# Pooling products one by one, and reciprocal roots on GpSimd

## The diff under test

Two parts. The order of the units: the four PM of block 0 stand one by one between the U units of block 1, those of block 1 between the last BP, BS and T1 units of block 0, and those of blocks 2 and 3 one after each of four UP units, where they stood as four in a row (block 0 after the second pair of gates, block 1 ahead of O, blocks 2 and 3 behind the 21st UP). The roots: all but those of the first two blocks' input norms are computed by GpSimd, as an add of the two halves where there are two, one operation that adds the epsilon and scales, and one power operation with the exponent -0.5 from a small constant tile. ScalarE's `root` and VectorE's `rstd_out` and `rstd_x1` go; VectorE waits for GpSimd's semaphores instead.

```diff
     for _kind in ("T1", "Q", "K", "V", "U"):
-        _add(_kind, _p, 4)
+        if _p and _kind == "U":
+            for _i in range(4):
+                UNITS.append(("U", _p, _i, 0))
+                UNITS.append(("PM", 0, _i, 0))
+        else:
+            _add(_kind, _p, 4)
 for _p in range(NP):
...
             UNITS.append(("GB", _p, _dc, 0))
-        if _p == 0 and _dc == 1:
-            _add("PM", 0, 4)
         if _dc:
...
                 UNITS.append((_kind, _p, _dc - 1, 0))
+                if _p == 0 and _dc >= 7:
+                    UNITS.append(("PM", 1, 2 * (_dc - 7) + _k, 0))
                 if _dc >= 7 and _p + 2 < NP:
                     UNITS.append(("T1", _p + 2, 2 * (_dc - 7) + _k, 0))
-    if _p == 0:
-        _add("PM", 1, 4)
     for _t in range(4):
...
         UNITS.append(("UP", _p, _f, 0))
-        if _f == 20 and _p + 2 < NP:
-            _add("PM", _p + 2, 4)
+        if 20 <= _f < 24 and _p + 2 < NP:
+            UNITS.append(("PM", _p + 2, _f - 20, 0))
     for _half in range(2):
...
         UH = sb("UH", [128, 64], F32)
-        ST = sb("ST", [128, 196], F32)
+        ST = sb("ST", [128, 192], F32)
         PZ = [es.enter_context(nc.psum_tensor("pz%d" % i, [128, 512], F32)) for i in range(3)]
...
             return ST[:, base + i:base + i + n]
-        MS1, MSO, MSP, MSX, MSA, MSB, R1, RO, RX, RD, VA, VB, T16, AV, EPC = 0, 16, 32, 48, 64, 80, 96, 112, 128, 144, 160, 164, 168, 184, 192
+        MS1, MSO, MSP, MSX, MSA, MSB, R1, RO, RX, RD, VA, VB, T16, NHF = 0, 16, 32, 48, 64, 80, 96, 112, 128, 144, 160, 164, 168, 184
...
         dfa, dfb, fin = sem("down_a"), sem("down_b"), sem("final")
-        rso, rsx, rsd, ac, epc = sem("root_out"), sem("root_x1"), sem("root_down"), sem("act_chain"), sem("eps")
+        rsn, rso, rsx, rsd, pc = sem("root_x"), sem("root_out"), sem("root_x1"), sem("root_down"), sem("pool_chain")
         qk_d, sg_d, rc_d, sc_d, su_d = sem("qk"), sem("sig"), sem("carry"), sem("scan"), sem("att")
...
+        def nroot(p, t):
+            return 2 * p + t // 2 + 1 if p < 2 else 4 * p - 3 + t
...
-            nch = 0
-            def chain(i):
-                nonlocal nch
-                nch += 1
-                i.then_inc(ac, 1)
-                e.wait_ge(ac, nch)
-            def root(key, out, i, ms, more, done):
-                e.wait_ge(sq, nsq[key])
-                v = st(ms, i)
-                if more is not None:
-                    v = st(AV, 0)
-                    chain(e.activation(v, st(ms, i), AF.Identity, bias=st(more, i)))
-                chain(e.activation(st(AV, 1), v, AF.Ln, bias=st(EPC, 0), scale=1.0 / 256))
-                e.activation(st(out, i), st(AV, 1), AF.Exp, scale=-0.5).then_inc(done, 1)
...
-            e.wait_ge(epc, 1)
             square_x(0)
...
                     if p >= 2 and a == 1:
-                        root(("p", 4 * p + j), RO, 4 * p + j, MSO, MSP, rso)
                         for t in {0: (), 1: (0,), 2: (1,), 3: (2, 3)}[j]:
                             square_x1(p, t)
-                            root(("x1", 4 * p + t), RX, 4 * p + t, MSX, None, rsx)
                 elif kind == "UP":
...
                     square(("db", 4 * p + a), bank(u), st(MSB, 4 * p + a), JK[:, 0:512])
-                    if p == NP - 1:
-                        root(("db", 4 * p + a), RD, 4 * p + a, MSA, MSB, rsd)
                 for k in range(SLOTS[n - 1] if n else 0, SLOTS[n]):
...
-            def rstd(out, i, n, ms, more=None):
-                if more is None:
-                    chain(e.tensor_scalar(out=st(VA, 0, n), in0=st(ms, i, n), scalar1=256 * EPS, scalar2=None, op0=ALU.add))
-                else:
-                    chain(e.scalar_tensor_tensor(out=st(VA, 0, n), in0=st(ms, i, n), scalar=256 * EPS, in1=st(more, i, n),
-                                                 op0=ALU.add, op1=ALU.add))
+            def rstd(out, i, n):
+                chain(e.tensor_scalar(out=st(VA, 0, n), in0=st(MS1, i, n), scalar1=256 * EPS, scalar2=None, op0=ALU.add))
                 rsqrt(st(VA, 0, n), st(out, i, n), st(VB, 0, n), n)
             def norm_x(i, stats):
-                e.wait_ge(sq, nsq[("x", i + stats - 1 if stats else i)])
-                if stats:
-                    rstd(R1, i, stats, MS1)
+                if i < 8:
+                    e.wait_ge(sq, nsq[("x", i + stats - 1 if stats else i)])
+                    if stats:
+                        rstd(R1, i, stats)
+                elif stats:
+                    e.wait_ge(rsn, i // 4 - 1)
                 if i % 4 >= 2:
...
                     e.wait_ge(xa, 4 * p + t - 1)
-                if p >= 2:
-                    e.wait_ge(rsx, 4 * (p - 2) + t + 1)
+                e.wait_ge(rsx, nroot(p, t))
                 e.scalar_tensor_tensor(out=h2(t), in0=x1(t), scalar=st(RX, 4 * p + t), in1=G3, op0=ALU.mult,
...
-            def rstd_out(p, t):
-                e.wait_ge(sq, nsq[("p", 4 * p + t + 1)])
-                rstd(RO, 4 * p + t, 2, MSO, MSP)
...
                 e.wait_ge(s_r[t], 16 * (p + 1))
-                if p >= 2:
-                    e.wait_ge(rso, 4 * (p - 2) + t + 1)
+                e.wait_ge(rso, nroot(p, t))
                 e.wait_ge(dv, VECS[("O", p, 1, t)])
...
-            def rstd_x1(p, t):
-                e.wait_ge(sq, nsq[("x1", 4 * p + t + 1)])
-                rstd(RX, 4 * p + t, 2, MSX)
...
                 if a % 2 == 0:
-                    e.wait_ge(sq, nsq[("db", i + 1)])
-                    rstd(RD, i, 2, MSA, MSB)
+                    e.wait_ge(rsd, 2 * p + a // 2 + 1)
                 e.scalar_tensor_tensor(out=HALF[a % 2], in0=HALF[a % 2], scalar=st(RD, i), in1=G4[:, 512:1024], op0=ALU.mult,
...
-            e.memset(st(EPC, 0), EPS).then_inc(epc, 1)
             e.wait_ge(s_gain[0], 16)
...
                     pooling(q, g, part)
-                for ago, b in ((1, UNITS[n - 1]), (2, UNITS[n - 2]), (3, UNITS[n - 3]), (7, UNITS[n - 7]), (8, UNITS[n - 8])):
+                for ago, b in ((2, UNITS[n - 2]), (3, UNITS[n - 3]), (8, UNITS[n - 8])):
                     if b[0] == "O" and b[1] < 2 and b[2] == 1 and b[3] % 2:
-                        if ago == 1:
-                            rstd_out(b[1], b[3] - 1)
-                        elif ago in (2, 3):
+                        if ago in (2, 3):
                             add_out(b[1], b[3] - 3 + ago)
-                        elif ago == 7:
-                            rstd_x1(b[1], b[3] - 1)
                         else:
...
                     i = 4 * p + a
-                    e.wait_ge(rsd, a + 1)
+                    e.wait_ge(rsd, 7 + a)
                     if a >= 2:
...
+            npc = 0
+            def chain(i):
+                nonlocal npc
+                npc += 1
+                i.then_inc(pc, 1)
+                e.wait_ge(pc, npc)
+            def root(key, out, i, n, ms, more, done):
+                e.wait_ge(sq, nsq[key])
+                v = st(ms, i, n)
+                if more is not None:
+                    v = st(out, i, n)
+                    chain(e.tensor_tensor(out=v, in0=st(ms, i, n), in1=st(more, i, n), op=ALU.add))
+                chain(e.tensor_scalar(out=st(out, i, n), in0=v, scalar1=256 * EPS, scalar2=1.0 / 256, op0=ALU.add, op1=ALU.mult))
+                e.tensor_tensor(out=st(out, i, n), in0=st(out, i, n), in1=st(NHF, 0, n), op=ALU.pow).then_inc(done, 1)
...
+            chain(e.memset(st(NHF, 0, 4), -0.5))
             for m, i in enumerate((1, 3, 5, 7)):
...
                 kind, p, a, j = u
+                for ago, b in ((1, UNITS[n - 1]), (7, UNITS[n - 7])):
+                    if b[0] == "O" and b[1] < 2 and b[2] == 1 and b[3] % 2:
+                        i = 4 * b[1] + b[3] - 1
+                        if ago == 1:
+                            root(("p", i + 1), RO, i, 2, MSO, MSP, rso)
+                        else:
+                            root(("x1", i + 1), RX, i, 2, MSX, None, rsx)
+                if kind == "BP" and a == 5 and p + 2 < NP:
+                    root(("x", 4 * p + 11), R1, 4 * p + 8, 4, MS1, None, rsn)
+                if kind == "O" and p >= 2 and a == 1:
+                    root(("p", 4 * p + j), RO, 4 * p + j, 1, MSO, MSP, rso)
+                    for t in {0: (), 1: (0,), 2: (1,), 3: (2, 3)}[j]:
+                        root(("x1", 4 * p + t), RX, 4 * p + t, 1, MSX, None, rsx)
                 if kind == "BS":
...
                 elif kind == "DN" and j == 7 and p == NP - 1:
+                    root(("db", 4 * p + a), RD, 4 * p + a, 1, MSA, MSB, rsd)
                     e.wait_ge(dv, VECS[u])
...
                     q, b = ENDS[n]
+                    if b % 2 == 0:
+                        root(("db", 4 * q + b + 1), RD, 4 * q + b, 2, MSA, MSB, rsd)
                     e.wait_ge(dfb, 4 * q + b + 1)
...
                 if u in CHUNK_OF and CHUNKS[CHUNK_OF[u]][1] == u:
```

## What the kernel has to compute

```python
def rmsnorm(x, gain):
    y = x * lax.rsqrt(jnp.mean(x * x, axis=-1, keepdims=True) + 1e-6)
    return y * gain

# x: (8, 2048, 1024)
h = rmsnorm(x, g_pre_mix)
u_pool, q, k, v = split(h @ w_in)                # 512 columns each
pooled = window_mean(u_pool) - u_pool            # 4 groups of 128 channels, windows 2, 4, 8, 16
y_pool = (pooled[g] @ w_pool_mix[g]) * pool_scale    # four 128x128 products, one for each group
y_pool = y_pool @ w_br_pool
y_sb = stick_breaking_attention(q, k, v) @ w_br_sb
gates = sigmoid(h @ w_gate + b_gate)
m = (g_pool * y_pool + g_sb * y_sb) @ w_out
x = x + rmsnorm(m, g_post_mix)
h2 = rmsnorm(x, g_pre_mlp)
x = x + rmsnorm(relu(h2 @ w_up) ** 2 @ w_down, g_post_mlp)
```

## Baseline

| what | before |
| --- | --- |
| median of 3 runs | 1175.47 us (1171.3 to 1187.86) |
| profiled execution, its own time | 1172.67 us |
| span of its slowest core | 1171.1 us |
| spans of the eight cores | 1161.0 to 1171.1 us |
| granted TensorE clock, by core | 0.955 to 0.962 |
| busy TensorE (matmul) | 1000.9 us, 85% |
| busy VectorE | 681.4 us, 58% |
| busy ScalarE | 593.7 us, 51% |
| busy GpSimd | 406.4 us, 35% |
| chain that ended last | PE 54%, DVE 16%, DMA 11%, issue 9%, ACT 6%, POOL 2% |

### Its profile

One profiled execution on the slowest core, in us unless ns is written; L12 is line 12 of the kernel. 1 busy time (PEld: TensorE's weight loads), 2 busy tenths in 40 slices (PEclk: granted clock), 3 DMA queues, 4 the chain that ended last, 5 costly groups with the idle time before them and its releaser, 6 DMA issues.

```text
span 1171.1 us, 20241 instructions; the slowest of 8 cores (1161.0 to 1171.1 us)
## 1 busy us (share of the span) xinstructions
PE 1000.9 (85%) x6241; PEld 474.6 (41%) x6352; DVE 681.4 (58%) x873; ACT 593.7 (51%) x1076; POOL 406.4 (35%) x431
## 2 busy tenths in 40 slices
PE   3787886989798787789989989996999979969996
PEld 1243333434344343344444444443444434434442
DVE  2276587849865466478797646755676563244301
ACT  3464654655555554446656545546665643263212
POOL 0034353233344456333333536650234463200003
PEclk9898998999899998899999989997999999979998
DMA  8903697778574837933847283562321414914441
GB/s 180 260 25 82 154 189 147 241 152 170 115 149 104 177 78 224 247 136 109 210 125 194 56 209 119 176 231 89 108 109 73 144 55 154 294 75 144 145 144 72
DMA packets 29864, 171.65 MB, mean 147 GB/s; under 512 B 4288, under 2 KB 4288, under 8 KB 16192
## 3 DMA queue, kind: packets, MB, share of 16 engines
q1 hardware_dynamic: 23184, 129.32, 32.6%
q0 software_dynamic: 6576, 41.03, 21.6%
HBM read 173.62 MB, written 37.75 MB: 180 GB/s over the span
## 4 chain that ended last, share of the span: by engine, by line
PE 54%; DVE 16%; DMA 11%; issue 9%; ACT 6%; POOL 2%; DVEq 1%; POOLq 0%; ACTq 0%; SPq 0%
PE pd L485 15%; PE pd L490 14%; DVE RR L744 6%; PE pd L467 6%; PE pt L438 4%; DMA WS<-w_down 3%; PE pd L480 3%; PE pd L456 3%; PE pd L475 3%; PE pz L412 3%; DMA WS<-w_gb 3%; DMA WS<-w_in 2%; PE po L425 2%; DMA ATB<-x 2%; PE pd L459 2%
## 5 line engine op out<-in xcount | busy, mean ns | idle before, releaser
L744 DVE TENSOR_TENSOR_SCAN RR<-pz,RR,MSK 128x512 f32<-128x512 f32 x192 | 235.6, 1269 | 108.9 <-ACT pz L542 104.9
L850 POOL TENSOR_TENSOR AA<-RR 128x1024 bf16<-128x1024 f32 (+3 forms) x160 | 267.6, 1673 | 6.1 <-POOL RR L837 1.5
L485 PE MATMUL pd<-H,WS 128*128 128x512 bf16 x996 | 232.0, 388 | 13.7 <-ACT H L571 6.4
L490 PE MATMUL pd<-WS,ATB 128*128 128x512 bf16 x988 | 231.7, 387 | 11.3 <-DMA WS<-w_down 9.3
L542 ACT ACTIVATE pz<-pz 128x512 f32<-128x512 f32 (+3 forms) x320 | 151.2, 513 | 121.3 <-PE pz L412 121.2
L485 PEld LDWEIGHTS pd<-H,WS 128*128 128x128 bf16 x1024 | 99.7, 100 | 129.6 <-issue 25.5
L549 ACT ACTIVATE AS<-pt 128x1024 bf16<-128x1024 bf16 (+3 forms) x160 | 143.7, 898 | 16.2 <-PE pt L438 15.7
L490 PEld LDWEIGHTS pd<-WS,ATB 128*128 128x128 bf16 x1024 | 99.2, 99 | 121.8 <-issue 18.9
L803 DVE TENSOR_TENSOR ATB<-pd,HB 128x512 bf16<-128x512 f32 x128 | 87.1, 686 | 99.3 <-ACT HB L607 94.4
L607 ACT ACTIVATE HB<-pd 128x512 f32<-128x512 f32 x128 | 76.5, 598 | 132.4 <-PE pd L485 114.9
L467 PE MATMUL pd<-HT,WS 128*128 128x512 bf16 x499 | 118.7, 389 | 19.2 <-DMA WS<-w_gb 14.2
(11 more groups left out here) (97 smaller groups left out, 939.6 us busy)
## 6 DMA issues: line engine op xcount, KB each, us to landing
WS<-wbf SPq DMA_DIRECT2D x54, 1024.0 KB, 6.1
wbf<-WS SPq DMA_DIRECT2D x22, 1024.0 KB, 11.1
WS<-wbf SPq DMA_DIRECT2D x20, 768.0 KB, 5.9
WS<-w_up POOLq DMA_DIRECT2D x12, 1024.0 KB, 11.1
WS<-w_down POOLq DMA_DIRECT2D x12, 1024.0 KB, 11.8
WS<-w_gb POOLq DMA_DIRECT2D x12, 768.0 KB, 10.3
X<-x SPq DMA_DIRECT2D x16, 512.0 KB, 10.5
out<-X SPq DMA_DIRECT2D x16, 512.0 KB, 8.8
```

What stands on the lines that cost most here:

```text
L485: i = e.matmul(bank(u), wblk(u, 8 * (a % 4) + k), H2[:, k, :], start=k == 0, stop=k == 7)
L490: i = e.matmul(bank(u), AT[:, 8 * (j % 4) + f, a * 128:(a + 1) * 128], wblk(u, 4 * f, 512), start=j % 4 == 0 and f == 0, stop=j % 4 == 3 a ...
L744: e.tensor_tensor_scan(out=r[:, hd, c0 + 1:513], data0=PZ[(2 * n + hd) % 3][:, c0:512], data1=MSK[:, 0:512 - c0], initial=1.0 if t["diag"] ...
L850: e.tensor_tensor(out=AA[n % 3][:, :, c0:512], in0=r[:, :, c0:512], in1=r[:, :, c0 + 1:513], op=ALU.subtract).then_inc(su_d, 1)
```

## Forecast, written ahead of the run

The span was taken as mostly TensorE's, with the change acting where TensorE stands still or waits. The terms 5 + 5 + 4 - 2 = 12 us gave 1164 us, with a range of 1151 to 1177 us.

## Timing with the edit

The edit saved 1.3% of the run time.

The kernel with the change takes 1163.11 us (median of 20 runs, 1156.86 to 1221.25) where the kernel before takes 1177.33 us (20 runs, 1168.36 to 1268.81). The ratio is 0.9874, 95% interval 0.9843 to 0.9904: faster by about 1.3%, some 14 us. The ratio is taken over the fast runs only, since the high ends of both ranges belong to slow runs, in which the cores of a die had a lower clock.

A forecast was written before the change was run, and what follows sets the result against it.

The forecast's parts named there:

- ScalarE's roots: Blocks 2 and 3, between out-projection and MLP: roots on GpSimd need no table; 2.5 us a block, 5 us for two.
- the products: Four pooling products in a row run out of banks; one by one, most eviction waits go: 5 us at four places.
- VectorE's chains: VectorE loses some 16 root chains of about 2 us, most running while TensorE has other work: 4 us gained.
- the tail: At the end, GpSimd computes the last tile's root only after both adds of the tile before: 2 us lost.
- the first root: Blocks 2 and 3, between out-projection and MLP: ScalarE's table load and root stand on the chain; about 1 us gained.
- the ring from tile to tile: Blocks 2 and 3: each further x1 root puts ScalarE's logarithm and exponential into it; 0.5 us for each of three tiles.
- The strongest way to end slower: Each of 36 roots costs GpSimd 1.2 us more than taken, half reaching the end: 22 us on top, 1185 us.

## Looking back

### Why the forecast of the time held, and which of its terms did not

The forecast was 1164 us, a gain of 12 us; measured were 1163.11 us and a ratio of 0.9874, some 14 us. It added up four terms: 5 us from ScalarE's roots, 5 us from the products, 4 us from VectorE's chains, 2 us lost in the tail. The sum came so near by luck: two terms were too small, and one was too large and left out a loss.

**What made the kernel faster.** Two things of about the same size. With the pooling products alone put one by one between other units the kernel takes 1165.74 us (ratio 0.9937), with VectorE's 16 root chains alone moved to GpSimd 1165.76 us (0.9931). ScalarE's 20 roots moved alone give 1173.47 us (1.0008), nothing. The two gains add up to the whole.

**The products (forecast 5 us, measured about 7 us).** The step was that four in a row run out of banks and wait for their evictions, and that most of this goes. The waits do go: those of matmuls ahead of the 16 products fell from 6.4 us to 0.4 us. But only 2.0 of the 6.4 us ended with the eviction of a product; the rest ended with evictions of units before them, which hold the banks. With the wait of the branch projection the four places had 2.4, 2.1, 1.4 and 1.8 us of waits, 7.7 us in all; the forecast had read the first place alone and counted 5 us. About half of the gain is block 0 alone, and it does not need the spacing: with its four products moved in a row to the place behind the U units (the end of block 1's input projection), and nothing else changed, the kernel takes 1170.21 us (ratio 0.9968). At the old place the branch projection came right behind the products and waited 1.25 us for their last eviction; at the new one the gates come next, which do not read them. With these 1.25 us, the 1.14 us ahead of the fourth product and the products' own work gone, the stage of block 0's gates is 3.7 us shorter, and it starts only 0.4 us later. The UP stages (the first half of the MLP) of blocks 0 and 1, where the products stay at the same place and are only spaced, gain 1.7 us each. Spacing block 1's products shows no gain: 2.1 us of waits ended, but up to block 0's MLP the kernel with all products spaced (254.3 us) is level with the one in which only block 0's were moved (254.5 us; before 257.7 us). In the former the output projection waits 1.0 us for GpSimd's sums of the branches on six of the eight cores, which it did not before.

**VectorE's chains (forecast 4 us, measured about 8 us).** The step was that each chain takes about 2 us but most run while TensorE has other work; this term was too low by half. Before the change, behind block 0's output projection, the chain for the output norm of tiles 2 and 3 looked like this (timeline of the kernel before):

```profile
219.67 1.89 POOL L850 TENSOR_TENSOR AA<-RR 128x1024 bf16<-128x1024 f32 x1
...
219.82 1.77 DVE L651 SCALAR_TENSOR_TENSOR ST<-ST 128x2 f32<-128x2 f32 x1
...
223.77 0.74 DVE L744 TENSOR_TENSOR_SCAN RR<-pz,MSK 128x128 f32<-128x128 f32 x2 [0.31 <-DVE ST L644]
```

and after the change, for the same tiles:

```profile
217.81 0.19 POOL L812 TENSOR_TENSOR ST<-ST 128x2 f32<-128x2 f32 x1
...
218.17 0.19 POOL L813 TENSOR_SCALAR ST<-ST 128x2 f32<-128x2 f32 x1 [0.16 <-POOL ST L812]
...
218.43 0.74 DVE L715 TENSOR_TENSOR_SCAN RR<-pz,MSK 128x128 f32<-128x128 f32 x2 [2.24 <-ACT pz L530]
218.51 0.70 POOL L814 TENSOR_TENSOR ST<-ST 128x2 f32<-128x2 f32 x1
...
219.38 2.84 DVE L658 SCALAR_TENSOR_TENSOR X<-ATB,ST,X 128x1024 f32<-128x1024 f32 x2 [0.21 <-POOL ST L814]
```

Before, the attention's scan had to wait until VectorE was through its chain, 219.82 to 223.46, 3.6 us; the first operation of it, 0.15 us elsewhere, took 1.77 us while GpSimd's subtraction ran beside it. After, the scan runs beside GpSimd's root, which takes 219.21 - 217.81 = 1.4 us. The Trainium skill, on the page "SBUF — State Buffer", section "SBUF: two separate sides", says that VectorE and GpSimd share a port pair that one of them holds for a whole instruction while the other blocks, for a VectorE operation with two SBUF inputs against a GpSimd operation that reads SBUF. By that rule such an operation is held until its neighbour is done; the trace agrees: the 1.77 us end at 221.59, and GpSimd's subtraction ends at 221.56.

At this scan TensorE still had other matmuls to run. It stood still for a later one of the same stage, behind the chain for the next norm of the same tiles, which lasted from 234.15 to 237.84 (timeline of the kernel before):

```profile
234.85 1.64 DVE L642 TENSOR_TENSOR ST<-ST 128x2 f32<-128x2 f32 x1 [0.29 <-DVE ST L637]
...
240.42 2.33 DVE L744 TENSOR_TENSOR_SCAN RR<-pz,MSK 128x512 f32<-128x512 f32 x2
241.78 0.39 PE L412 MATMUL pz<-KT,QT 64*128 64x512 bf16 x2 [2.33 <-DVE RR L744]
```

Every core waited for scans in this stage, 3.1 us in the median; with VectorE's roots alone moved TensorE does not wait for one there.

That VectorE's time ahead of a scan is on the path was also shown by putting the chains back, unused, behind the operations that need the roots: 1210.94 us against 1165.76 us, with 27 us more of TensorE's waits for scans and a lower granted clock (0.940 against 0.961). The gain lies where attention and norms meet: the stage from block 0's output projection to its MLP went from 58.2 to 55.0 us with VectorE's roots alone moved, block 1's from 54.7 to 52.2. Block 1's gates also got shorter (76.1 to 72.8 us): TensorE's waits for scans fell there from 3.2 to 1.25 us, and a core spent 10.2 instead of 13.7 us at the lower clock. At the ends of the MLP nothing was gained: there GpSimd's root stands behind its own subtraction. The wait of TensorE for the scan at the end of block 0's MLP is 3.86 us after the change, and was 3.82 us.

Over the whole kernel, with VectorE's roots alone moved, TensorE's waits fell from 148.7 to 143.4 us, 4.8 us of this for scans, and the time at the lower clock from 100 to 90 us a core (medians of the eight cores, one execution each). So the waits, 5.3 us, come near to the forecast term. The rest goes with the clock, which the forecast did not have; that the shorter waits kept the clock up fits these numbers and was not tested by itself.

**ScalarE's roots (forecast 5 us, measured nothing with the tail).** The step was that GpSimd's root needs no table and leaves ScalarE free for the next square: 1 us at the first root of blocks 2 and 3, and 0.5 us for each of three further tiles. That mechanism was right: the table load went, and the ring from tile to tile fell from 4.59 to 4.06 us. The term was too large, 3.6 us instead of 5: the stages from output projection to MLP of blocks 2 and 3 shrank by 2.0 and 1.6 us. Three tiles at 0.53 us are 1.6 us, so the first root brought at most some 0.4 us and not 1 us. GpSimd's root (1.26 us) is no shorter than ScalarE's without its table load (0.97 us, 1159.47 to 1160.44 in the tail before); it only lies beside ScalarE's other work. And about 1.5 us were given back at once, which the forecast did not have. Behind the output projection TensorE mostly waits for the norms: after the change it was busy for 3.0 of the last 9.7 us before block 2's MLP, with a granted clock of 0.53. In the first 4 us of the MLP the clock was 0.50 (1.2 GHz, the lower of its two levels), and in the next 4 us, behind dense matmuls, 0.93. After the change more of the MLP's first matmuls run at half clock than before. The first 4 us of block 2's MLP in stretches before and after (busy us of PE, PEld, DVE, ACT and POOL with counts, then granted clock, DMA share and GB/s); the kernel before:

```profile
818.08:822.08 4.00, 4.00 (x14) 1.62 (x14) 0.36 (x1) 0.60 (x1) 0.00 (x0) 0.71 0.00 0
```

and after the change:

```profile
799.74:803.74 4.00, 4.00 (x10) 1.47 (x11) 0.00 (x0) 0.33 (x1) 0.00 (x0) 0.50 0.02 4
```

At least fourteen matmuls (some records are missing before) against ten in the same 4 us. Over the eight cores, the time at half clock in the first 12 us of that MLP is 3.0 us before, 4.6 us after the change and 4.6 us with ScalarE's roots alone moved (medians; 24 us times one minus the granted clock). At half clock 1.6 us more cost 0.8 us, which is what the UP half of that MLP got longer (71.1 to 71.9 us). The delay lies at its start: when VectorE has evicted the sixth of the 32 UP units, 0.7 us of it is there (15.9 us from the first matmul before, 16.6 us after).

**The tail (forecast 2 us lost, measured 2.5 us).** Right, and for the reason given: GpSimd comes to the last root only behind both adds of the tile before. These 2.5 us and the 1.5 us given back to the clock eat the 3.6 us.

**The strongest way to end slower** was that each root costs GpSimd 1.2 us more than taken, half of which reaches the end (1185 us). The forecast gave no cost of a root by which to judge the 1.2 us. The power operation took 716 ns in the mean, a whole root 1.26 us with nothing beside it, and all 36 roots 44.5 us of GpSimd; that much did not make the kernel slower.

### What to carry to other kernels

When an in-order engine feeds both a norm and a recurrence, count its small operations by what stands behind them in its queue, not by their share of the span: a chain of eight operations of some 0.16 us each, drawn out to 3.7 us where GpSimd worked beside it, stood ahead of a scan, and TensorE then waited 2.3 us. Before spacing small products out, look at what follows them: moving four of them, still in a row among the units, from ahead of the unit that reads them to ahead of units that do not brought some 4 us, about as much as spacing all the others. A root moved to an engine that works in order must be placed ahead of that engine's long operations, or it waits for them: in the tail that cost 2.5 us. And look at the granted clock next to the waits: it added to one gain here and took back a part of another.

### What the runs showed of the hardware that was not expected

- GpSimd's power operation on one column of 128 partitions took about 0.55 us, on two columns 0.70 to 0.73 us; with VectorE busy beside it up to 1.44 us on one column and 1.59 us on two (after the change).
- Small operations were held up in both directions. VectorE's first operation of a root chain, 0.15 us elsewhere, took 1.77 us beside GpSimd's subtraction; GpSimd's add of one column took 0.19 us with nothing beside it, but 1.11 us while VectorE's add of 1024 columns ran (behind block 2's output projection after the change, starts at 788.92 and 788.71).
- With the stage ahead of block 2's MLP, in which TensorE mostly waits, 2 us shorter, TensorE's clock was at the lower level for 1.6 us more of that MLP, and 0.8 us of the 2 us were given back.
- Waits of TensorE came with a lower clock: with VectorE's chains put back, unused, TensorE waited 29 us more, and the time at the lower clock grew from 90 to 146 us a core.
